# A state-space scan whose step covers four tokens and four groups instead of two tokens and two groups

## The diff under test

- A step takes four tokens at a time (Q = 64 elements) and two pairs of groups in both directions, so that the operations on VectorE and GpSimd keep their sizes and the steps are 16 instead of 32. The decay is the fourth power of the factor.
- The two pairs lie behind one another in one scan, so the decay becomes a buffer with a zero at the restart, written by ScalarE for each step (`decays`).
- The tables are unmasked powers, four for the drives (`bT`) and four for the outputs (`cT`). The input tile is masked by ScalarE instead (`masked_tile`), the output tables are masked by ScalarE for each step (`masked_outputs`), and the drives of a step are 64 matmuls of 64 columns (before, 8 of 128 per step), the outputs 32 of 64 (before, 8 of 128 per step).
- The terms inside a group of four tokens are three lags, formed per step on PE (`lags`, 8 matmuls of 96 columns), masked by ScalarE (`own_tables`) and used in 24 matmuls of 64 to 192 columns per 128 channels (`own`). The former `lag0` (128 matmuls of 32 columns ahead of the scan) is gone. Its input is loaded per 128 channels.
- The powers of the drive tables (18 operations of 1024 elements) and the fractions of turns of all steps (16 of 1024) are formed by GpSimd beside the feed-forward layer, in place of its 8 masking operations; ScalarE's two phase operations and VectorE's angle operation per step are gone.
- Buffers are laid out anew; the split input of the following product lies elsewhere, and the add after it walks the tokens with stride four.

```diff
@@ -1005,29 +1001,34 @@
 
 SG, SP_, SN = 64, 16, 64
 ST = 2 * SG // 2
-NP = ST // 2
-C = T // 2
-
-
-DRIVE_BANKS = 0, 1, 4
-TURN_BANK = 5
-ANGLE_BANKS = 6, 7
-LAG0_BANK = 3
-SUM_BANK = 5
-LAG0_CHUNK = 16
-TABLE_TICK = 47
-PHASE_TICK = 42
-LAMBDA_TICK, LAMBDA_B_TICK = 7, 27
-
-
-def pairs(ap):
-
-    return ap.rearrange("p (c s) -> p s c", s=2)
-
-
-def halves(ap):
-
-    return ap.rearrange("p (s c) -> p s c", s=2)
+STEPS = ST // 4
+PH = 4
+Q = T // PH
+C = 2 * Q
+LAGS = PH - 1
+
+
+TURN_BANK = 4
+LAG_BANK = 5
+SUM_BANK = 4
+Y_BANK = 6
+LAMBDA_TICK, FACTOR_TICK, STARTED_TICK, TABLE_TICK = 8, 22, 28, 46
+DRIVE_OPS, ANGLE_OPS = 18, 16
+
+
+def step_at(q):
+
+    return q % 2 * KT + q // 2
+
+
+def phases_apart(ap):
+
+    return ap.rearrange("p (c s) -> p s c", s=PH)
+
+
+def phases(ap):
+
+    return ap.rearrange("p (s c) -> p s c", s=PH)
...
+    def drive_powers(self, pool):
+
+        Lr, Li, t = self.lam_rows[:, 0, :], self.lam_rows[:, 1, :], self.other
+
+        def done(ins):
+            self.drive_ops += 1
+            ins.then_inc(self.k.s5_drive_table.s, 1)
+
+        def formed():
+            pool.wait_ge(self.k.s5_drive_table.s, self.drive_ops)
+        pool.wait_ge(self.side.s, self.s0 + 48)
+        pool.wait_ge(self.rows.s, 16 + 16 * 2 * KT)
+        for p in range(PH - 1):
+            re, im = self.bT[:, p, 0, :], self.bT[:, p, 1, :]
+            new_re, new_im = self.bT[:, p + 1, 0, :], self.bT[:, p + 1, 1, :]
+            done(pool.tensor_tensor(t, im, Li, ALU.mult))
+            done(pool.tensor_tensor(new_re, re, Lr, ALU.mult))
+            formed()
+            done(pool.tensor_tensor(new_re, new_re, t, ALU.subtract))
+            formed()
+            done(pool.tensor_tensor(t, re, Li, ALU.mult))
+            done(pool.tensor_tensor(new_im, im, Lr, ALU.mult))
+            formed()
+            done(pool.tensor_tensor(new_im, new_im, t, ALU.add))
+            formed()
+        assert self.drive_ops == DRIVE_OPS
+
+    def fractions(self, pool):
+
+        k = self.k
+        time = const(k, "time")[:, 0:T:PH].rearrange("p (o n) -> p o n", o=1)
+        near = self.other.rearrange("p (c n) -> p c n", n=Q)
+        big = spread(spread(k.round_c[:, :].rearrange("p (c n) -> p c n", n=1), 1, 16), 2, Q)
+
+        def done(ins):
+            self.angle_ops += 1
+            ins.then_inc(k.s5_ang.s, 1)
+            pool.wait_ge(k.s5_ang.s, self.angle_ops)
+        pool.wait_ge(self.V.s, self.v0 + STARTED_TICK)
+        for g in (0, 1, 3, 2):
+            if g == 2:
+                pool.wait_ge(self.V.s, self.v0 + TABLE_TICK)
+            turns = self.turns[:, g, :].rearrange("p (c n) -> p c n", n=Q)
+            rate = self.y[:, 16 * g:16 * (g + 1)].rearrange("p (c o) -> p c o", o=1)
+            done(pool.tensor_tensor(turns, spread(time, 1, 16), spread(rate, 2, Q), ALU.mult))
+            done(pool.tensor_tensor(near, turns, big, ALU.add))
+            done(pool.tensor_tensor(near, near, big, ALU.subtract))
+            done(pool.tensor_tensor(turns, near, turns, ALU.subtract))
+        assert self.angle_ops == ANGLE_OPS
 
...
         elif b == FT - 1:
-            self.table(act, 0)
-            self.table(act, 1)
-
-    def phases(self, act):
-
-        act.wait_ge(self.V.s, self.v0 + PHASE_TICK)
-        self.phase(act, 0)
-        self.phase(act, 1)
-
-    def clear(self, pool):
-
-        pool.wait_ge(self.V.s, self.v0 + TABLE_TICK)
-        for n in range(2, ST // LAG0_CHUNK):
-            self.fetch_own(pool, n)
-        pool.memset(self.kd, 0.0).then_inc(self.k.s5_cleared.s, 1)
+            act.wait_ge(self.V.s, self.v0 + TABLE_TICK)
+            act.wait_ge(k.s5_ang.s, ANGLE_OPS)
+            for q in range(3):
+                self.table(act, q)
 
...
+        def power(p, part):
+
+            X, Z, newX, newZ = self.cT[:, p, 0, :, :], self.cT[:, p, 1, :, :], self.cT[:, p + 1, 0, :, :], self.cT[:, p + 1, 1, :, :]
+            if part == 0:
+                mul(t, Z, wide(self.li))
+                mul(newX, X, wide(self.lr))
+            elif part == 1:
+                add(newX, newX, t)
+                mul(t, X, wide(self.li))
+            else:
+                mul(newZ, Z, wide(self.lr))
+                sub(newZ, newZ, t)
...
+            def rows_of(q, jl):
+                j = q % 2 * 2 + jl
+                return slice(32 * j, 32 * j + 32), 32 * j
 
             def drives(q):
 
-                if q % 4 == 0:
-                    pe.wait_ge(k.norm_out.s, b_h + q // 4 + 1)
+                kt = q // 2
+                if q % 2 == 0:
+                    pe.wait_ge(s_hm.s, kt + 1)
                 if q >= 2:
                     pe.wait_ge(s_free.s, q - 1)
-                mm = {}
                 for d in range(2):
                     for a in range(2):
-                        for s in range(2):
-                            for p in (q, q + 1):
-                                kt, j = order[p]
-                                rows = slice(32 * j, 32 * j + 32)
-                                mm[p] = pe.matmul(k.ps[:, DRIVE_BANKS[p % 3], (2 * d + a) * C:(2 * d + a + 1) * C],
-                                                  t.bT[rows, int(s == d), a, d, kt, :, :].rearrange("p a b -> p (a b)"),
-                                                  k.h[rows, kt, s * C:(s + 1) * C], start=(s == 0), stop=(s == 1), tile_position=(32 * j, 0))
-                mm[q].then_inc(s_bu.s, 1)
-                mm[q + 1].then_inc(s_bu.s, 1)
+                        for jl in range(2):
+                            rows, at = rows_of(q, jl)
+                            col = kt % 2 * T + (2 * d + a) * Q
+                            for s in range(PH):
+                                power = PH - 1 - s if d == 0 else s
+                                table = t.bT[rows, power, a, :].rearrange("p (t d n) -> p t d n", d=2, t=KT)[:, kt, d, :]
+                                for half in range(2):
+                                    mm = pe.matmul(k.ps[SN * half:SN * half + SN, at // 32, col:col + Q], table,
+                                                   hm[rows, kt % 2, half, s * Q:(s + 1) * Q], start=(s == 0), stop=(s == PH - 1),
+                                                   tile_position=(at, SN * half))
+                mm.then_inc(s_bu.s, 1)
+
+            def lags(q):
+
+                kt = q // 2
+                pe.wait_ge(s_cm.s, q + 1)
+                if q % 2 == 0:
+                    pe.wait_ge(k.s5_bn_here.s, 16 * (kt + 1))
+                if q >= 2:
+                    pe.wait_ge(s_kd.s, q - 1)
+                for d in range(2):
+                    for a in range(2):
+                        for jl in range(2):
+                            rows, at = rows_of(q, jl)
+                            of = 2 * d + jl
+                            mm = pe.matmul(k.ps[rows, LAG_BANK, d * LAGS * 32:(d + 1) * LAGS * 32], t.own_b[:, a, q % 2 * 4 + of, :],
+                                           cm[:, q % 2, a:2 * LAGS:2, of, :], start=(a == 0), stop=(a == 1), tile_position=(0, at))
+                mm.then_inc(s_lag.s, 1)
 
             def own(kt):
 
-                for s in range(2):
-                    mm = pe.matmul(k.ps[:, 2 + kt % 2, s * C:(s + 1) * C], kd[:, s, kt, :], k.h[:, kt, s * C:(s + 1) * C],
-                                   start=False, stop=True, skip_group_check=True)
-                return mm
+                pe.wait_ge(s_kd.s, 2 * kt + 2)
+                for lag in range(LAGS):
+                    for d in range(2):
+                        first_in, first_out = (0, lag) if d == 0 else (1 + lag, 1)
+                        n = (LAGS - lag) * Q
+                        for j in range(4):
+                            rows = slice(32 * j, 32 * j + 32)
+                            pe.matmul(k.ps[rows, Y_BANK + kt % 2, first_out * Q:first_out * Q + n], kd[rows, kt % 2, d * LAGS + lag, :],
+                                      k.h[rows, kt, first_in * Q:first_in * Q + n], start=(lag == 0 and d == 0 and j >= 2),
+                                      stop=(lag == LAGS - 1 and d == 1 and j < 2), tile_position=(32 * j, 32 * j), skip_group_check=True)
+
+            def outputs(q):
+
+                kt = q // 2
+                pe.wait_ge(s_prod.s, q + 1)
+                for d in range(2):
+                    near = LAGS if d == 0 else 0
+                    for s in (near, *(s for s in range(PH) if s != near)):
+                        power = 0 if s == near else (s + 1 if d == 0 else PH - s)
+                        to, of = (0, 0) if s == near else ((1, 0) if d == 0 else (0, 1))
+                        n = Q if s == near else Q - 1
+                        for v in range(2):
+                            for jl in range(2):
+                                rows, at = rows_of(q, jl)
+                                mm = pe.matmul(k.ps[rows, Y_BANK + kt % 2, s * Q + to:s * Q + to + n], cm[:, q % 2, 2 * power + v, 2 * d + jl, :],
```

(208 more changed lines are left out.)

234 lines of the change are left out of this document (73 added, 161 removed).

## The program it belongs to

```python
def _s5_direction(u, lam_re, lam_im, log_dt, b_re, b_im, c_re, c_im, reverse):
    f32 = jnp.float32
    lam = lax.complex(lam_re.astype(f32), lam_im.astype(f32))
    dt = jnp.exp(log_dt.astype(f32))[:, None]
    lam_bar = jnp.exp(lam * dt)
    b_bar = ((lam_bar - 1.0) / lam)[..., None] * lax.complex(b_re.astype(f32), b_im.astype(f32))
    bu = lax.complex(jnp.einsum('bsgp,gnp->bsgn', u, b_bar.real),
                     jnp.einsum('bsgp,gnp->bsgn', u, b_bar.imag))
    a = jnp.broadcast_to(lam_bar, bu.shape)

    def combine(e1, e2):
        a1, x1 = e1
        a2, x2 = e2
        return a1 * a2, a2 * x1 + x2

    _, hs = lax.associative_scan(combine, (a, bu), axis=1, reverse=reverse)
    c = lax.complex(c_re.astype(f32), c_im.astype(f32))
    return jnp.einsum('gpn,bsgn->bsgp', c, hs).real

def s5_mixer(h, lam_re, lam_im, log_dt, b_re, b_im, c_re, c_im, d_skip, w_glu):
    b, s, d = h.shape
    hf = h.astype(jnp.float32)
    u = hf.reshape(b, s, S5_GROUPS, S5_GROUP)
    y_fwd = _s5_direction(u, lam_re[0], lam_im[0], log_dt[0], b_re[0], b_im[0], c_re[0], c_im[0], False)
    y_bwd = _s5_direction(u, lam_re[1], lam_im[1], log_dt[1], b_re[1], b_im[1], c_re[1], c_im[1], True)
    y = (y_fwd + y_bwd).reshape(b, s, d) + d_skip.astype(jnp.float32) * hf
    g = jax.nn.gelu(y).astype(h.dtype)
    val, gate = jnp.split(g @ w_glu, 2, axis=-1)
    return val * jax.nn.sigmoid(gate)

def t5_bucket(rel):
...
        elif kind == 1:
            mix = s5_mixer(h, s5_lambda_re[j], s5_lambda_im[j], s5_log_dt[j], s5_b_re[j], s5_b_im[j],
                           s5_c_re[j], s5_c_im[j], s5_d[j], s5_w_glu[j])
```

## Baseline

| | before |
|---|---|
| time, median of 3 runs (lowest, highest) | 2388.33 us (2383.70, 2388.99) |
| the profiled execution, time | 2375.55 us |
| its span | 2373.7 us |
| granted TensorE clock, mean | 0.971 |
| PE busy | 2221.8 us (94%) |
| VectorE (DVE) busy | 1620.5 us (68%) |
| ScalarE (ACT) busy | 1302.2 us (55%) |
| GpSimd (POOL) busy | 932.1 us (39%) |

### Its profile

How to read it: one execution, slowest core, us unless ns; L and a number is a source line. 1 busy time by engine, 2 the same in 40 slices (tenths; PEclk the granted TensorE clock), 3 DMA queues, 4 the chain that set the end, 5 groups by cost and what they waited for, 6 DMA issues and landing times.

```text
span 2373.7 us, 45911 instructions
## 1 busy us (share of the span) xinstructions
PE 2221.8 (94%) x17790; PEld 2022.3 (85%) x17790; DVE 1620.5 (68%) x2822; ACT 1302.2 (55%) x2272; POOL 932.1 (39%) x798
## 2 busy tenths in 40 slices
PE   7999877999999999899999999999998899998997
PEld 7999766988888998788888899788888888987886
DVE  3779897588631776687578756838867656546874
ACT  4543665466444666665456556646644455545662
POOL 1311598022168555421012147752214445455211
PEclk9999899999999999999999999999999889999999
DMA  5675300455636544355445554334563222223552
GB/s 189 206 206 186 100 2 1 142 186 187 202 133 185 162 135 133 126 190 194 147 146 191 197 174 151 131 116 151 188 199 122 75 88 84 89 87 127 188 198 94
DMA packets 103723, 344.59 MB, mean 145 GB/s; under 512 B 16176, under 2 KB 22000, under 8 KB 103136
## 3 DMA queue, kind: packets, MB, share of 16 engines
q1 hardware_dynamic: 102432, 339.16, 43.1%
q0 software_dynamic: 1088, 2.61, 0.5%
HBM read 340.56 MB, written 1.16 MB: 144 GB/s over the span
## 4 chain that ended last, share of the span: by engine, by line
PE 76%; DVE 9%; POOL 6%; issue 5%; ACT 3%; ACTq 0%; POOLq 0%; DVEq 0%
PE ps L177 23%; PE ps L176 11%; PE ps L164 10%; PE ps L165 10%; PE ps L166 10%; PE ps L174 2%; POOL s_parts L1518 2%; POOL lo L141 1%; PE ps L175 1%; POOL s_parts L1523 1%; POOL s_parts L1524 1%; DVE ps L2096 1%; ACT hi L102 1%; PE ps L1802 1%; DVE h_parts L373 1%
## 5 line engine op out<-in xcount | busy, mean ns | idle before, releaser
L102 ACT ACTIVATE hi<-raw 128x1024 fp32r<-128x1024 f32 x623 | 651.0, 1053 | 304.9 <-PE ps L177 151.8
L124 DVE TENSOR_TENSOR lo<-raw,hi 128x1024 fp32r<-128x1024 f32 x421 | 511.7, 1222 | 155.0 <-ACT hi L102 154.4
L141 POOL TENSOR_TENSOR lo<-raw,hi 128x512 fp32r<-128x512 f32 x384 | 496.1, 1319 | 283.2 <-ACT hi L102 282.9
L177 PE MATMUL ps<-h_parts,hi 128*128 128x512 f32 x1540 | 553.8, 398 | 0.0
L164 PE MATMUL ps<-h_parts,hi 128*128 128x256 f32 x1624 | 484.8, 299 | 29.8 <-POOL lo L141 9.9
L165 PE MATMUL ps<-h_parts,hi 128*128 128x256 f32 x1624 | 467.9, 288 | 0.0
L166 PE MATMUL ps<-h_parts,lo 128*128 128x256 f32 x1624 | 467.7, 288 | 0.0
L176 PE MATMUL ps<-h_parts,lo 128*128 128x256 f32 x1540 | 434.2, 282 | 3.5 <-DVE h_parts L373 3.5
L164 PEld LDWEIGHTS ps<-h_parts,hi 128*128 128x128 f32 x1624 | 320.0, 197 | 38.7 <-issue 14.2
L177 PEld LDWEIGHTS ps<-h_parts,hi 128*128 128x128 f32 x1540 | 291.7, 189 | 59.8
L165 PEld LDWEIGHTS ps<-h_parts,hi 128*128 128x128 f32 x1624 | 320.5, 197 | 0.6
(11 more groups left out here) (548 smaller groups left out, 4031.9 us busy)
## 6 DMA issues: line engine op xcount, KB each, us to landing
raw<-in_weights SPq DMA_DIRECT2D x623, 512.0 KB, 3.3
at_bias<-bias_group SPq DMA_DIRECT2D x64, 64.0 KB, 2.7
consts<-in_consts SPq DMA_DIRECT2D x1, 1314.5 KB, 10.5
s_cT<-in_s_b SPq DMA_DIRECT2D x1, 1024.0 KB, 7.8
s_cw<-in_s_c SPq DMA_DIRECT2D x1, 1024.0 KB, 9.9
s_parts<-in_s_bn SPq DMA_DIRECT2D x4, 256.0 KB, 9.4
s_cT<-s_rows POOLq DMA_DIRECT2D x16, 64.0 KB, 9.7
at_bias<-bias_groups SPq DMA_DIRECT2D x16, 64.0 KB, 2.7
```

The costliest lines, as they stand in the source:

```text
L102: act.activation(k.hi[:, item % CUT, :], k.raw[:, item % RAW, :], ACT.Copy).then_inc(k.item_rounded, 1)
L124: engine.tensor_tensor(k.lo[:, item % CUT, :], k.raw[:, item % RAW, :], k.hi[:, item % CUT, :].bitcast(F32), ALU.subtract)\
L141: ins = pool.tensor_tensor(k.lo[:, item % CUT, at], k.raw[:, item % RAW, at], k.hi[:, item % CUT, at].bitcast(F32), ALU.subtract)
L177: return pe.matmul(out, wh, both, start=False, stop=stop, **more)
```

## A guess before measuring

The scan, bound by GpSimd at 138 us, would become bound by PE at 6.8 us per step, 108 us for 16 plus about 3 us; giving back about 27 and 5 us, 2388 - 32 = 2356 us, between 2328 and 2380 us.

## On the chip

New time over old: 1.0149, so slower.

| | before | after |
|---|---|---|
| time, median of 4 runs each (lowest, highest) | 2386.01 us (2381.49, 2388.99) | 2418.59 us (2417.31, 2429.88) |
| ratio, with its 95% interval | | 1.0149 (1.0119 to 1.0179) |
| profiled execution, its span | 2373.7 us | 2427.9 us |
| granted TensorE clock, mean | 0.971 | 0.951 |
| PE busy | 2221.8 us | 2254.2 us |

The kernel became slower by 32.6 us in the medians (28 to 43 us by the interval of the ratio).

A forecast was written before the change was run, and what follows sets the result against it.

The forecast's parts named there:

- GpSimd's 34 new operations beside the feed-forward layer: Feed-forward layer, PE busy 186.62 of 188 us: operations of 1024 elements fit GpSimd's idle time, costing nothing unless slowing VectorE.
- The strongest way to the slower side: Scan: small matmuls do not overlap at all; 16 steps take 205 us, kernel about 2455 us; chance of slower 0.07.
- PE becomes the bound of the scan at 6.8 us per step: Scan: PE cannot keep up with GpSimd's 69 us; 16 steps take 108 us, plus about 3 us for a longer start.
- drives: PE's part of a scan step: 64 matmuls, two overlapping at a time, at 56 ns each, 3.6 us.
- outputs: PE's part of a scan step: 32 matmuls at 56 ns each, 1.8 us.
- lags: PE's part of a scan step: 8 matmuls of 96 columns at 84 ns each, 0.7 us.
- own terms: PE's part of a scan step: matmuls inside a token group, four at a time, 0.65 us per step.
- ScalarE, put at 4.5 us per step: Scan: masks, decays and tables on ScalarE, about 4.5 us per step by estimate, stay below PE.
- The scan gives back 32 us: Scan: about 27 us against 138 us, some 5 us more from matmuls dropped ahead of it and better overlap.
- GpSimd's operations take about 2.6 us each: Feed-forward layer: each of GpSimd's 34 new operations of 1024 elements takes about 2.6 us.

## Review

### Why the prediction was wrong

The prediction was 32 us faster; measured was 32.6 us slower. The main cause of the measured time: 34 operations of 1024 elements with two SBUF tensors, which the change gives to GpSimd beside the feed-forward layer, hold up VectorE there. VectorE's busy time in that stage rises from 152 to 214 us, PE waits 48.5 us for VectorE's split of the weights, and the stage takes 58 us more. With these operations made small (most powers and all turns left out) and all else of the change kept, the kernel took 2359.1 us instead of 2418.6; with 34 such operations of unused result added to the kernel before, that took 2446.4 us instead of 2387.7. That the loss is as large as the forecast gain is chance.

Point by point:

- **GpSimd's 34 new operations beside the feed-forward layer "fit in its idle time and cost nothing unless they slow VectorE".** This step failed: the term was put at nothing and measured about 58 us. They fit in its idle time, and they slow VectorE. The reservation was made and then given no price and no place among the ways to the other side. The row beside it, VectorE busy 152 of 188 us, held the warning: only 36 us of slack, against 93 us of such operations. With 34 operations of equal size with one tensor and a constant each, the kernel took 2362.8 us, so what costs is the operation with two tensors and not GpSimd's being busy.
- **The strongest way to the slower side** was put down as small matmuls that do not overlap. They do overlap: 64 drives took 2.78 us, where 7.2 us stood for no overlap. The matmul step was not the danger.
- **PE becomes the bound of the scan at 6.8 us per step.** Right. 7.1 us were measured, PE busy 99.5 of 107 us, and 6.9 us with GpSimd's side operations made small. The terms: drives 2.8 us (3.6 predicted), outputs 1.9 us (1.8), lags 0.85 us (0.7), own terms 1.0 us (0.65). The sum of 6.5 us is nearer than its terms, since their errors cancel in part; the rest up to 7.1 us are waits and stretches of half clock. ScalarE, put at 4.5 us per step without a working, is busy 52.1 of the 107 us, 3.3 us per step, and stays below PE as forecast. In what order the drives are issued was in no term: with the row blocks alternating, 64 of them took 2.09 us and a step 6.5 us.
- **The scan gives back 32 us.** The mechanism holds. With GpSimd's side operations small, the kernel is 28.6 us faster than before (2359.1 against 2387.7 us), and its trace has 24.9 us less from the end of the feed-forward stage to the end of the scan (130.0 against 154.9 us). In the changed kernel itself this part is 18.6 us shorter, with a granted clock of 0.85 in the scan steps against 0.95 before.
- **GpSimd's operations take about 2.6 us each.** In the trace they take 1.95 to 3.4 us, 93 us for 34 or 2.7 in the mean, so the size was right. The contention costs GpSimd too: the same operation (L1165) takes 2.40 us at 276.73 us and 3.23 us at 207.82 us, beside VectorE's splits.
- **The clock.** Between 160 and 240 us it was granted at 0.66 to 0.76 in the mean, part of the time at the lower level of 1.2 GHz, after PE had begun to stand still (15.4 of 20 us busy from 140 to 160 us, at a clock of 0.99); with the small operations it was 1.00 in the whole stage. It is part of the loss, not its source. From the end of that stage to the end of the scan, 136.3 us at a clock of 0.81 stand against 130.0 us at 0.87 for the same instructions with the small operations; in the feed-forward stage its share was not measured by itself.

What a mend brings was measured: with the powers moved to VectorE, three of the fractions' four operations given one tensor only, and the drives' row blocks alternating, the kernel takes 2368.5 us, ratio to the kernel before 0.9925 (0.9899 to 0.9951). It leaves nothing of the computation out. The 19 us to the 2349.5 us of the kernel with small side operations and the same drives lie in the feed-forward stage: it ends 21 us later (at 278.8 instead of 257.6 us), PE waits 18.6 us for VectorE in it, and VectorE is now busy 186.6 us.

### What to carry to other kernels

Before work is moved to an idle GpSimd, look at what VectorE does at the same time: if both have operations with two SBUF tensors, count GpSimd's time as time that may be taken from VectorE (here 62 us of 93), and compare it with VectorE's slack in that stage, not with GpSimd's. Operations of GpSimd with one tensor and a constant cost the stage 9 us here instead of 58, and VectorE's operations with an operand in PSUM kept their time. When a stage lengthens, read which engine's unchanged instructions got longer; sums over the whole span, which here stayed within 5 us for both engines, hide it.

### What the runs showed of the hardware

- While GpSimd works through back-to-back operations of two SBUF tensors, VectorE's operation of two SBUF tensors of 256 elements mostly takes 1.5 to 2.6 us instead of 0.42, and one of 1024 elements 3.3 us instead of 1.22; with an operand in PSUM the one of 256 elements stays at 0.42 us. Beside GpSimd's operations of one tensor and a constant, the one of 256 elements mostly stays at 0.42 us and one of 1024 mostly takes 1.22 or 2.05 us.
- GpSimd's operation of 1024 fp32 elements with one tensor was no shorter than the one with two: 2.8 to 3.4 us against 2.4 to 3.4 us for the powers. A multiplication of 64 elements by a per-partition scalar took 1.18 us in the mean, so 64 of them cost 73.6 us of GpSimd.
- fp32 matmuls of 32 rows, 64 output columns and 64 streamed columns took 43 ns each with neighbours on two parts of the array and 33 ns with neighbours on four.
